# One staging list from w_ada to w_out in the front of a two-layer transformer kernel: single w_ada units between the Fourier steps and heads, o columns ahead of q, k and v

### What does this kernel compute?

```python
def first_block(x, c, w_ada, b_ada, norm1_w, w_in, b_gates, mlstm_norm_w, w_out, ...):
    mod = jax.nn.silu(c) @ w_ada + b_ada                       # w_ada: 2048 x 12288
    shift1, scale1, gate1, shift2, scale2, gate2 = jnp.split(mod, 6, axis=-1)
    h = modulate(rms_norm(x, norm1_w), shift1, scale1)
    p = h @ w_in                                               # columns: u_f 1024, q 512, k 512, v 1024, o 1024, gates 16
    u_f, q_in, k_in, v_in, o_gate, gates = ...
    y_f = fourier_mix(u_f)                                     # real part of an FFT over tokens and groups of 256 columns
    y_m = mlstm_bidirectional(q_in, k_in, v_in, gates, mlstm_norm_w) * sigmoid(o_gate)   # 4 heads
    mix = jnp.concatenate([y_f, y_m], axis=-1)
    x = x + gate1 * (mix @ w_out)                              # w_out: 2048 x 2048
    h2 = modulate(rms_norm(x, norm2_w), shift2, scale2)
    ...                                                        # feed-forward with gate2, then the second block
```

### What does the change do?

The loads of w_in, w_ada and w_out in the front become one list of 112 places over the four slots. In the last quarter of w_in, 12 instead of 8 of the second 32 w_ada units are taken; the other 20 are used singly between and inside the Fourier steps and heads. The first w_out unit stands ahead of the last two w_ada units in the list, and the other fifteen behind. The column groups of w_in are taken in the order Fourier, o, q and k, v; the sigmoid of o runs on ScalarE after the split of the last w_in unit, and the Fourier steps begin before the last w_in unit has been added up. Of gate1's 32 half units, 21 are weighed in the first three quarters, 3 in the last, 4 in the Fourier steps and 4 beside w_out. The sum of scale2 is turned after the heads, into another bank.

```diff
--- before.py
+++ after.py
@@ -69,7 +69,7 @@
-    order = [("in", 32, 32), ("ada2", 2 * KC, 0), ("out1", 16, 16)]
+    order = [("front", 64, 32), ("out1", 16, 16)]
...
@@ -92,10 +92,15 @@
+COLUMN_GROUP = (0, 1, 6, 7, 2, 3, 4, 5)
+IN_LAST = (0, 3, 5, 8, 10, 13, 15, 18)
+ADA2_LAST = ((0, 1), (2,), (3, 4), (5,), (6, 7), (8,), (9, 10), (11,))
+
+
 def in_place(n):
     q, i = divmod(n, 8)
-    return 8 + 16 * q + (IN_PLACE[i] if q < 3 else 2 * i)
+    return 8 + 16 * q + (IN_PLACE[i] if q < 3 else IN_LAST[i])
...
@@ -106,7 +111,14 @@
-    return 57 + 2 * v if v < 8 else 64 + v
+    if v < 12:
+        return next(56 + IN_LAST[i] + 1 + group.index(v) for i, group in enumerate(ADA2_LAST) if v in group)
+    return 64 + v if v < 30 else 65 + v
+
+
+def out_place(u):
+
+    return 94 if u == 0 else 96 + u
...
@@ -420,29 +424,38 @@
-        def fetch(at, src, whole, count, used):
+        def fetch(at, src, chunks, count, used):
...
             dst = slot(at % SLOTS)
-            sp.dma_start(dst if whole else dst.rearrange("p (k n) -> p k n", k=4), src).then_inc(landed[at % SLOTS], 16)
+            if chunks > 1:
+                dst = dst.rearrange("p (k n) -> p k n", k=chunks)
+            sp.dma_start(dst, src).then_inc(landed[at % SLOTS], 16)
             freed[at % SLOTS] = (used, count)
...
             col = i // 4 * D + q * 512
-            fetch(ada_place(a), ada_parts[i % 4][:, :, col:col + 512], False, a + 1, S["ada_used"])
+            fetch(ada_place(a), ada_parts[i % 4][:, :, col:col + 512], 4, a + 1, S["ada_used"])
...
-            q, i = divmod(n, 8)
-            fetch(in_place(n), in_parts[q][:, :, i * 512:(i + 1) * 512], False, n + 1, split_made)
+            q, col = n // 8, COLUMN_GROUP[n % 8] * 512
+            fetch(in_place(n), in_parts[q][:, :, col:col + 512], 4, n + 1, split_made)
...
             at = (3 + v // KC) * D
-            fetch(ada2_place(v), ada[v % KC][:, at:at + D], True, ADA + v + 1, S["ada_used"])
+            fetch(ada2_place(v), ada[v % KC][:, at:at + D], 1, ADA + v + 1, S["ada_used"])
+
+        out_parts = I["w_out"].rearrange("(c k p) n -> c p k n", p=P, k=2)
+
+        def fetch_out(u):
+
+            col = u // 8 * HALF
+            fetch(out_place(u), out_parts[u % 8][:, :, col:col + HALF], 2, 32 + u + 1, split_made)
...
@@ -454,10 +467,15 @@
             fetch_in(24 + i)
-            fetch_ada2(i)
-        for v in range(8, 2 * KC):
+            for v in ADA2_LAST[i]:
+                fetch_ada2(v)
+        for v in range(12, 30):
             fetch_ada2(v)
-        load("out1", 8, 2, rows(I["w_out"], 0, 8))
+        fetch_out(0)
+        fetch_ada2(30)
+        fetch_ada2(31)
+        for u in range(1, 16):
+            fetch_out(u)
         load_ffn(0)
...
@@ -574,7 +592,7 @@
         spread_row(I["mlstm_norm_w"], D - 1024)
-        for n in range(20, 32):
+        for n in range(17, 32):
             pool.wait_ge(S["late_acc"], n - 1)
...
@@ -1097,6 +1122,8 @@
                 act.activation(crow[:, :], crow[:, :], ACT.Ln).then_inc(S["f_act"], 1)
+                act.wait_ge(S["tile_copied"], 28)
+                act.activation(o_sig[:, :], o_sig[:, :], ACT.Sigmoid).then_inc(S["rows_taken"], 2)
...
@@ -1125,8 +1152,6 @@
             act.activation(duo(xt_hi, g), turned_duo(g), ACT.Copy).then_inc(S["four2_hi"], 1)
-        act.wait_ge(S["tile_copied"], 32)
-        act.activation(o_sig[:, :], o_sig[:, :], ACT.Sigmoid).then_inc(S["rows_taken"], 2)
         act.wait_ge(S["ec_copied"], 1)
...
@@ -1139,18 +1164,18 @@
             if h >= 2:
-                split("out1", 16, 0, h - 2)
+                split_out(h - 2)
         head_squares(act, HEADS1 - 1)
...
         act.activation(stats[:, 16:24], stats[:, 8:16], ACT.Sqrt).then_inc(S["f_act"], 1)
-        split("out1", 16, 0, 2)
+        split_out(2)
         for g in range(4):
             if g == 2:
-                split("out1", 16, 0, 3)
+                split_out(3)
             act.wait_ge(S["ym_copied"], g + 1)
...
         for u in range(4, 16):
-            split("out1", 16, 0, u)
+            split_out(u)
             if u == 14:
...
@@ -1866,7 +1898,8 @@
                 quarter_lo(q)
-            late(n, 1)
+            if (i if q < 3 else n in (25, 27, 29)):
+                late(n - 1 - q if q < 3 else 21 + (n - 25) // 2, 1)
             if n == 22:
...
@@ -1912,6 +1945,7 @@
             rest(duo(xt_lo, g), turned_duo(g), duo(xt_hi, g), S["mix_lo"])
+            late(24 + g, 1)
             if g == 1:
...
@@ -1950,9 +1984,7 @@
             else:
-                split("out1", 16, 0, 0)
-                take_sum(4, bank(2, 0, 16), 6)
-                scale_of(1)
+                split_out(0)
             dve.wait_ge(S["num_made"], h + 1)
...
@@ -1979,7 +2011,9 @@
             last.then_inc(S["num_taken"], 1)
-        split("out1", 16, 0, 1)
+        split_out(1)
+        take_sum(4, bank(4, 0, 16), 6)
+        scale_of(1)
         dve.wait_ge(S["h_ssq"], 8)
...
@@ -2005,8 +2039,12 @@
         for u in range(4, 16):
-            split("out1", 16, 0, u)
-            if u == 8:
+            split_out(u)
+            if u == 4:
+                late(28, 2)
+            elif u < 7:
+                late(25 + u, 1)
+            elif u == 8:
                 copy_sum(7, 0, ADA + 2 * KC + 1)
...
@@ -2850,7 +2889,8 @@
         for i in range(8):
-            ada2(i)
+            for v in ADA2_LAST[i]:
+                ada2(v)
             in_unit(24 + i)
...
@@ -2871,7 +2911,7 @@
-        pe.wait_ge(S["tile_copied"], 32)
+        pe.wait_ge(S["tile_copied"], 31)
         pe.wait_ge(S["dft_in"], 32)
...
@@ -2883,22 +2923,30 @@
+        def four2(g, c):
+
+            for v, (at, n) in enumerate(((0, P + 1), (P + 1, P - 1))):
+                for m in range(MT):
+                    a = m * 512 + v * T + c * P
+                    last = pe.matmul(bank(4 + g, c * T + at, n), four[:, a:a + P],
+                                     dft2[:, m * T + at:m * T + at + n], start=m == 0, stop=m == 1)
+            return last
+
         four1(0)
+        ada2(12)
         for g in range(4):
...
                 four1(g + 1)
-            for v in ((8, 9, 10), (11, 12, 13), (14, 15), (16, 17, 18))[g]:
-                ada2(v)
-            if g == 3:
+                ada2((13, 15, 18)[g])
+            else:
                 turn_sum(3, 64, 0, 5)
+                ada2(20)
+            if g == 1:
+                pe.wait_ge(S["tile_copied"], 32)
             pe.wait_ge(S["four1_copied"], g + 1)
-            for c in range(2):
-                for v, (at, n) in enumerate(((0, P + 1), (P + 1, P - 1))):
-                    for m in range(MT):
-                        a = m * 512 + v * T + c * P
-                        last = pe.matmul(bank(4 + g, c * T + at, n), four[:, a:a + P],
-                                         dft2[:, m * T + at:m * T + at + n], start=m == 0, stop=m == 1)
-            last.then_inc(S["four2"], 1)
+            four2(g, 0)
+            ada2((14, 16, 19, 21)[g])
+            four2(g, 1).then_inc(S["four2"], 1)
             if g == 1:
...
@@ -2906,6 +2954,8 @@
                 last.then_inc(S["ec_made"], 1)
+                ada2(17)
+        ada2(22)
         pe.wait_ge(S["mod_made"], 5)
...
@@ -2923,10 +2973,8 @@
                 scores(h + 1)
-                for v in ((19, 20, 21, 22, 23), (24, 25, 26, 27), (28, 29, 30, 31))[h]:
-                    ada2(v)
-            else:
-                turn_sum(2, 0, 1, 6)
+                ada2(23 + 3 * h)
+                ada2(24 + 3 * h)
             pe.wait_ge(S["pt_made"], h + 1)
...
@@ -2938,12 +2986,14 @@
                                          start=s == keys[0], stop=s == keys[-1])
+                if d == 0 and h < HEADS1 - 1:
+                    ada2(25 + 3 * h)
             last.then_inc(S["num_made"], 1)
-        pe.wait_ge(S["mod_made"], 6)
-
+        turn_sum(4, 0, 1, 6)
         pe.wait_ge(S["num_taken"], 4)
...
         rows_half("out1", 8, 0, 0, at_out1, units=range(2), ready=S["mix_lo"])
+        pe.wait_ge(S["mod_made"], 6)
         pe.wait_ge(S["h_done"], 1)
...
             for k in range(2):

...
```

More of the change, by code:

```diff
@@ L360, in load, with body @@
             first, split, _ = plan[name]
-            def body(i, fresh):
+            def body(i):
                 for u in range(body_units):
                     moves = fetch(i, u)
[L365 to L368, removed]
+                    sp.wait_ge(split_made, split + (i * body_units + u - SLOTS + 1))
                     for dst, src in moves:
                         sp.dma_start(dst, src).then_inc(landed[u % SLOTS], 16)
-            if name == "out1":
-                body(0, True)
-                start = 1
-            else:
[L376 to L381, removed]
+            if n_iter == 1:
+                body(0)
+            else:
+                with sp.Fori(0, n_iter) as i:
+                    body(i)
         def tiles(w, off=0):
@@ L559, in _ @@
         pool.wait_ge(S["norm_xhat"], 2)
```

(29 more changed lines are left out.)

### What does the profiler show before the change?

How to read it: one execution, slowest core, us unless ns; L and a number is a source line. 1 busy time by engine, 2 the same in 40 slices (tenths; PEclk the granted TensorE clock), 3 DMA queues, 4 the chain that set the end, 5 groups by cost and what they waited for, 6 DMA issues and landing times.

```text
span 3566.0 us, 45458 instructions
## 1 busy us (share of the span) xinstructions
PE 3420.5 (96%) x18594; PEld 2874.5 (81%) x18594; DVE 2015.6 (57%) x2034; ACT 1538.5 (43%) x1567; POOL 324.9 (9%) x379
## 2 busy tenths in 40 slices
PE   7998889999999999999999899999999999999998
PEld 4774678888888888888888799898888788888886
DVE  2663557775566554444444579895455544444445
ACT  3332346653455443333333455663443443333333
POOL 1000000000000000000000147661000000000000
PEclk9998999999999999999999999999899999999999
DMA  9997667777666666976556656667225555555553
GB/s 355 362 337 289 192 188 226 231 219 225 190 183 191 194 197 177 206 201 198 189 189 189 174 148 159 164 168 248 86 84 200 171 189 190 189 193 189 189 190 140
DMA packets 532585, 713.20 MB, mean 200 GB/s; under 512 B 12872, under 2 KB 349056, under 8 KB 526913
## 3 DMA queue, kind: packets, MB, share of 16 engines
q1 hardware_dynamic: 511616, 643.87, 57.3%
q0 software_dynamic: 16016, 62.66, 6.9%
q10 hardware_dynamic: 4784, 4.27, 0.4%
HBM read 698.94 MB, written 11.80 MB: 199 GB/s over the span
## 4 chain that ended last, share of the span: by engine, by line
PE 80%; DVE 8%; ACT 5%; DMA 4%; issue 3%; POOL 1%; ACTq 0%; SPq 0%; DVEq 0%; POOLq 0%
PE ps L2700 9%; PE ps L2702 9%; PE ps L2701 9%; PE ps L2556 8%; PE ps L2560 8%; PE ps L2557 8%; PE ps L2488 7%; PE ps L2489 3%; DVE w_lo L1448 3%; ACT w_hi L878 3%; DMA stage<-in_w_ada 2%; PE ps L2507 2%; PE ps L2508 2%; PE ps L2509 2%; PE ps L2520 1%
## 5 line engine op out<-in xcount | busy, mean ns | idle before, releaser
L1448 DVE TENSOR_TENSOR w_lo<-stage,w_hi 128x2048 fp32r<-128x2048 f32 x496 | 1144.0, 2307 | 1151.8 <-ACT w_hi L878 1151.2
L878 ACT ACTIVATE w_hi<-stage 128x2048 fp32r<-128x2048 f32 x496 | 949.5, 1914 | 1389.2 <-PE ps L2702 574.3
L2700 PE MATMUL ps<-w_hi,xt 128*128 128x512 f32 x1408 | 552.8, 393 | 3.4 <-DVE xt L1499 1.8
L2702 PE MATMUL ps<-w_hi,xt 128*128 128x512 f32 x1408 | 550.1, 391 | 0.0
L2701 PE MATMUL ps<-w_lo,xt 128*128 128x512 f32 x1408 | 549.8, 390 | 0.0
L2488 PE MATMUL ps<-xt,w_hi 128*128 128x512 f32 x1320 | 471.4, 399 | 6.6 <-DVE w_lo L1448 6.6
L2556 PE MATMUL ps<-w_hi,hid_hi 128*128 128x512 f32 x1152 | 449.6, 390 | 5.8 <-DVE w_lo L1448 5.8
L2557 PE MATMUL ps<-w_lo,hid_hi 128*128 128x512 f32 x1152 | 448.3, 389 | 0.0
L2489 PE MATMUL ps<-xt,w_lo 128*128 128x256 f32 x1320 | 371.0, 281 | 0.0
L2560 PE MATMUL ps<-w_hi,hid_lo 128*128 128x512 f32 x1152 | 354.8, 389 | 0.0
L2700 PEld LDWEIGHTS ps<-w_hi,xt 128*128 128x128 f32 x1408 | 265.7, 189 | 59.1 <-issue 2.3
(11 more groups left out here) (443 smaller groups left out, 4501.4 us busy)
## 6 DMA issues: line engine op xcount, KB each, us to landing
stage<-in_w_in SPq DMA_DIRECT2D x92, 1024.0 KB, 5.8
stage<-in_w_up SPq DMA_DIRECT2D x88, 1024.0 KB, 5.7
stage<-in_ffn_w_gate SPq DMA_DIRECT2D x88, 1024.0 KB, 5.2
stage<-in_ffn_w_up SPq DMA_DIRECT2D x88, 1024.0 KB, 5.1
stage<-in_ffn_w_down SPq DMA_DIRECT2D x88, 1024.0 KB, 5.5
stage<-in_w_ada SPq DMA_DIRECT2D x64, 1024.0 KB, 8.4
stage<-in_w_down SPq DMA_DIRECT2D x44, 1024.0 KB, 5.7
stage<-in_w_out SPq DMA_DIRECT2D x32, 1024.0 KB, 5.5
```

Of the source, the lines that this page charges most:

```text
L878: act.activation(w_hi[:, u % 2 * UNIT:(u % 2 + 1) * UNIT], slot(u % SLOTS), ACT.Copy).then_inc(hi_made, 1)
L1448: dve.tensor_tensor(w_lo[:, part], slot(u % SLOTS), w_hi[:, part].bitcast(F32), ALU.subtract).then_inc(split_made, 1)
L2700: pe.matmul(dst, chunk(xt_hi, k, m), wh, start=k == 0, stop=False)
L2702: last = pe.matmul(dst, chunk(xt_lo, k, m), wh, start=False, stop=k == KC - 1)
```

### How long did it take before?

| | |
|---|---|
| median of 3 runs | 3565.72 us (3561.81 to 3568.55) |
| the profiled execution: own time / span | 3567.82 us / 3566.0 us |
| mean granted TensorE clock | 0.977 |
| busy share of the span: PE, VectorE, ScalarE, GpSimd | 96%, 57%, 43%, 9% |
| chain of waits: PE, VectorE, ScalarE, DMA | 80%, 8%, 5%, 4% |
| HBM read | 698.94 MB, 199 GB/s over the span |

### What did the forecast say?

The front's end was taken as bound by the order of TensorE's work and transfers, not by either alone. Half of 32.0 us (16 us) plus the sigmoid's 1.9 us gave about 18 us less: 3548 us, range 3538 to 3559.

### What happened to the run time?

Change in run time: -0.34%.

The changed kernel takes 3554.93 us (median of 12 runs, 3548.78 to 3558.31) against 3565.89 us before (12 runs); the ratio is 0.9966, with a 95% interval of 0.9958 to 0.9974. The profiled execution has a span of 3551.8 us.

The account below looks back on a forecast made before the run.

Parts of the forecast that it names:

- half of the 32.0 us: Fourier steps, heads and first w_out unit: of 32.0 us of transfers in the chain of waits, 16 us counted as gained.
- 7.83 of those 32.0 us: End of the front: the chain's wait for the first w_out unit's transfer, 7.83 us, counted within the half gained.
- the sigmoid's 1.91 us: Sigmoid of o in the chain of waits: taking it earlier, behind a unit's matmuls, gains its 1.9 us whole.
- four more w_ada units in the last quarter: Last quarter of w_in: four extra units balanced by three half-megabyte gate pieces leaving the quarters before; no net time.
- the gate pieces might make VectorE wait: Between Fourier steps and heads: some 3 us at each of eight, eating the gain and more, 3573 us; chance of slower 0.04.

### Why the prediction came close, and where its terms were off

**The main cause.** The kernel became faster by 0.34% (ratio 0.9966, 0.9958 to 0.9974; 3565.89 to 3554.93 us) because TensorE now takes the w_ada units one at a time between its other work. With the same 12 units left in the last quarter of w_in, and only the other 20 in bunches of two and three again, the kernel took 3564.6 us, the time of before (ratio 0.9999, 0.9990 to 1.0009). With 8 units in that quarter and 24 in bunches of two to five, as before, and the rest as changed, it took 3571.7 us, 0.19% more than before the change. Not all of that is the spacing: with the first w_out unit early in the list, TensorE waits within the last bunch for the two units behind it, 3.8 us in the first of these kernels and 4.5 us in the second, against 1.6 us in the changed one. The other way round, with the single units alone, 12 of them in the last quarter, and the columns, the sigmoid, the gate pieces and w_out as before (the sum of scale2 still turned behind the heads, as in the kernel with 24 units in bunches, whose heads took 57.1 us, about the 57.4 of before), it took 3559.4 us (0.9984, 0.9974 to 0.9993). That is a little under half of the gain by time; the stretch from the last quarter of w_in to the first w_out product was 11.6 us shorter, of 12.7 in the changed kernel, but in its profiled execution that stretch started 4.6 us later than before.

**How it works.** TensorE runs its products in the order of the program: before the change five w_ada products (from 334.75 us) stand ahead of the first head's value product (342.80 us). A bunch (of two to five units before) in front of a product means that the product waits for the last of the bunch's transfers, and the ring's four slots of 1 MB come free close together (four units within 5.62 us from 334.75 us before the change); while TensorE and VectorE are busy with a head, the slots stand full and the ring rests. The transfer rate in 40 steps from 320 to 345 us, first before and then after, shows the rest (zeros) and how it shrank:

```profile
GB/s 419 433 419 446 236 118 39 0 0 0 0 0 0 0 0 0 0 0 0 0 0 0 0 0 0 26 0 0 223 144 380 393 419 262 210 262 367 354 380 433
```
```profile
GB/s 433 419 400 426 400 446 413 406 439 413 419 419 393 400 419 249 170 111 52 0 0 0 79 144 223 406 419 433 236 197 354 367 393 367 446 446 374 197 269 236
```

The Trainium skill, on the page "Perfetto Trace Analysis", section "Optimization Strategy", says that where the most-contended engine changes over time, interleaving the regimes may help. The trace agrees: from 300 to 320 and from 320 to 340 us the transfers ran at 416 and 102 GB/s before, at 380 and 303 GB/s after (2.1 of 13.65 MB of these are gate pieces that moved there).

**That half of the 32.0 us were to be had that the chain of waits before spent in four transfers among Fourier steps and heads, 16 us:** the size came out near, in part by luck. The Fourier steps and heads together (from the first Fourier product to the first w_out product) went from 93.2 to 78.6 us, 14.6 less. The 32.0 us left out a fifth transfer of the chain, 5.01 us at 336.75 us; and they are whole transfers, under which TensorE worked for most of the time. In the two stretches TensorE stood idle for 20.3 us before, 7.8 of them waiting for w_ada, and for 13.3 us after, 3.4 of them waiting for w_ada. So 7.0 of the 14.6 us are idle time. The other 7.6 are busy time: some 3.5 of them are the products of four units that moved into the last quarter and are paid there, and with the rest the mean granted clock of the two stretches rose from 0.84 to 0.91. Nothing in the rows gave the half; it was a guess.

**That 7.83 of those 32.0 us belonged to the first w_out unit:** wrong, though it was counted only within the half. With that unit fetched behind all w_ada units again the kernel took 3550.5 us (ratio 0.9964, 0.9951 to 0.9977), not more than the changed kernel. The chain of waits before did run through this transfer, as ScalarE held the last head's exponential behind it until 370.30 us; but VectorE finished the head before at 370.44 us and its next product with those exponentials began at 371.44, so on that way taking the transfer away could give 1.0 us (read from the timeline; in the kernel before, this unit alone was not moved). (TensorE's wait of 4.50 us for the sum of scale2, copied by ScalarE behind the same exponential, went together with it; that sum is now turned behind the heads, which was not tried alone, and TensorE waits 4.44 us for VectorE ahead of the same value product.) Asking for it early also costs: two w_ada units then stand behind it, and the chain after runs 9.16 us through the transfer of one of them; the third head's value product then comes 9.8 us after the second's, and 8.5 us with the unit fetched behind.

**That the sigmoid's 1.91 us were won whole:** not shown, and at most in part. With the sigmoid of o put back behind the Fourier steps VectorE waits 2.94 us for ScalarE, TensorE's two w_ada units ahead of the first head's value product begin 1.2 us later, and that product comes 11.2 instead of 11.0 us after the first score product, as the two units happened to run at a higher granted clock (0.70 against 0.52). The kernel then took 3556.0 us (ratio 0.9976, 0.9965 to 0.9986), which these runs do not tell from the changed kernel.

**That four more w_ada units in the last quarter are balanced by three gate pieces fewer ahead of it** (half units of w_ada for gate1, which VectorE weighs and adds up)**:** wrong; this step was mis-sized by 1.9 us. The last quarter starts at 226.38 us, before at 226.69, and takes 64.3 us instead of 62.4. TensorE is 100% busy there, at a granted clock of 1.00, so the four products are paid in full: 3.5 us, the difference to the 60.9 us of the kernel with eight units in that quarter. Some 1.5 us of it come back (62.4 less 60.9): before, TensorE waited 1.38 us for the last addition ahead of the Fourier steps, and now it does not. With the gate pieces beside w_in again the quarter began at 228.02 us, no later than in other kernels with the pieces moved (up to 229.14 us), and the kernel took 3553.7 us: that fewer transfers ahead of the quarter buy anything is not shown.

**That the gate pieces might make VectorE wait some 3 us at each of eight places:** it happened once, beside w_out, where VectorE waited 3.26 us for one piece. The chain of waits after runs through that transfer (6.34 us from 398.69 us), but TensorE's next w_out product waited only 0.18 us for VectorE, and gate1's folding product on TensorE comes at 414.3 us instead of 427.1, which is 12.8 us earlier, where the heads had ended 13.0 us earlier. Ahead of the first head one weighing of 1.28 us does lie on the path, with 0.94 us.

**Sum:** 17.9 us were forecast, taken as 18; 11.0 by the medians and 12.7 up to the first w_out product were measured. Of the 5.2 us between 17.9 and 12.7 there are 3.3 missing in the Fourier steps and heads (16 and 1.9 forecast, 14.6 measured) and 1.9 in the last quarter (nothing forecast). The forecast of 3548 us (3538 to 3559) was 7 us low.

**What stays open:** why the kernel with the single units alone starts its last quarter 4.6 us later than before. Its granted clock in the first 45 us was 0.84 in that profiled execution and 1.00 before; but the kernel with 24 units in bunches also had 0.84 there and started its last quarter at 228.55 us, only 1.9 us later than before. The o columns ahead were not tried alone, nor were bunches with the first w_out unit behind them.

### What carries over to other kernels?

Where one in-order engine eats both streamed units and dependent steps, give it one unit between every two steps rather than a bunch in front of one: the slots then come free evenly, the ring rests less, and the engine has something to do in each dependency wait. A transfer or an operation that the chain of waits names is worth only the time until the next-latest input of the same step; read that from the timeline before it is counted as gain. Moving work ahead into a stretch where the engine is 100% busy costs its full time there, 3.5 us here for four units.

### What did the runs show of the hardware?

One head's value product, 12 matmuls of 257 columns, took 2.87 us in three heads before the change, and 5.49 us in the last head, after TensorE had waited 4.50 us for ScalarE; after the change the last head's took 4.55 us, behind a wait of 4.44 us for VectorE. So a wait of that length cost a second time. The granted clock of the windows shows it: 0.74 from 360 to 380 us before, a mean of the two levels (2.4 GHz is 1.00, 1.2 GHz half of it), and 1.00 where TensorE had no wait (250 to 280 us). Not every wait did: from 340 to 360 us, with three waits of 1.4 us each, the clock was 1.00 too. The Trainium skill, on the page "TensorE: Matmul & The Clock Gate", Part 1, tells of a gate that passes all or half of the clock's pulses by how busy TensorE has been; 5.49 against 2.87 us, a ratio of 1.9, agrees with half. With single units the clock was higher: from the first score product to the first w_out product the mean granted clock went from 0.79 (325 to 383 us) to 0.84 (324 to 370 us), in the Fourier steps from 0.91 to 1.00.
